# Delta layer: unscaled q and k with the logarithms of their lengths in the exponents, a rearranged inverse, a shorter recurrence and one turning stage

**Profile.** How to read it: one execution, slowest core, us unless ns; L and a number is a source line. 1 busy time by engine, 2 the same in 40 slices (tenths; PEclk the granted TensorE clock), 3 DMA queues, 4 the chain that set the end, 5 groups by cost and what they waited for, 6 DMA issues and landing times. The chain is left out here.

```text
span 2581.0 us, 42724 instructions
## 1 busy us (share of the span) xinstructions
PE 2109.1 (82%) x17078; PEld 1869.0 (72%) x17078; DVE 1679.0 (65%) x2786; ACT 936.9 (36%) x1379; POOL 145.2 (6%) x128
## 2 busy tenths in 40 slices
PE   5839669988556997897697786789976899999997
PEld 2839359977446996773677685789965677899996
DVE  2572768876776885673225566368999777666665
ACT  1300533423243342322223353344456333444443
POOL 1000000000000000530001050000000000000000
PEclk9965889998868999996769998899999999999998
DMA  5717158847024880411000001457700666555554
GB/s 181 277 30 172 35 221 323 306 159 276 21 99 164 319 316 27 138 58 65 3 1 5 4 1 75 172 179 230 218 27 3 213 214 220 206 181 194 181 194 140
DMA packets 167341, 377.55 MB, mean 146 GB/s; under 512 B 12521, under 2 KB 111593, under 8 KB 154985
## 3 DMA queue, kind: packets, MB, share of 16 engines
q1 hardware_dynamic: 157794, 365.48, 41.6%
q10 hardware_dynamic: 9360, 9.44, 1.0%
HBM read 363.87 MB, written 11.01 MB: 145 GB/s over the span
## 5 line engine op out<-in xcount | busy, mean ns | idle before, releaser
L1136 DVE TENSOR_TENSOR experts_v_lo<-experts_v,experts_v_hi 128x1024 fp32r<-128x1024 f32 x128 | 156.9, 1225 | 97.5 <-ACT experts_v_hi L1110 97.0
L1084 PE MATMUL experts_py<-experts_v_hi,experts_c_hi 128*128 128x512 f32 x512 | 204.3, 399 | 17.8 <-DVE experts_v_lo L1136 17.4
L1291 PE MATMUL ffn_pa<-all_h_hi,ffn_u_hi 128*128 128x256 f32 x704 | 198.9, 283 | 21.5 <-DVE ffn_u_lo L1350 21.5
L1110 ACT CAST experts_v_hi<-experts_v 128x1024 fp32r<-128x1024 f32 x128 | 134.3, 1049 | 220.5 <-PE experts_py L1088 110.7
L1085 PE MATMUL experts_py<-experts_v_lo,experts_c_hi 128*128 128x512 f32 x512 | 201.3, 393 | 0.0
L1292 PE MATMUL ffn_pa<-all_h_lo,ffn_u_hi 128*128 128x256 f32 x704 | 198.3, 282 | 0.0
L1293 PE MATMUL ffn_pa<-all_h_hi,ffn_u_lo 128*128 128x256 f32 x704 | 198.3, 282 | 0.0
L1088 PE MATMUL experts_py<-experts_v_hi,experts_c_lo 128*128 128x512 f32 x512 | 158.4, 391 | 0.0
L2752 PE MATMUL route_pa<-all_h_hi,route_u_hi 128*128 128x256 f32 x512 | 146.6, 286 | 8.8 <-DVE route_u_lo L2637 8.8
L1291 PEld LDWEIGHTS ffn_pa<-all_h_hi,ffn_u_hi 128*128 128x128 f32 x704 | 134.5, 191 | 23.5 <-DVE ffn_u_lo L1350 21.9
L1070 PE MATMUL experts_pa<-all_h_hi,experts_u_hi 128*128 128x256 f32 x512 | 145.3, 284 | 2.0 <-DVE experts_u_lo L1131 2.0
(11 more groups left out here) (576 smaller groups left out, 6006.9 us busy)
## 6 DMA issues: line engine op xcount, KB each, us to landing
experts_v<-in_peer_v SPq DMA_DIRECT2D x128, 512.0 KB, 3.4
ffn_u<-in_ffn_columns SPq DMA_DIRECT2D x44, 1024.0 KB, 7.8
ffn_ada_w<-in_ada_w SPq DMA_DIRECT2D x36, 1024.0 KB, 5.6
route_u<-in_peer_u SPq DMA_DIRECT2D x64, 512.0 KB, 3.7
experts_u<-in_peer_u SPq DMA_DIRECT2D x64, 512.0 KB, 4.5
ffn_v<-in_ffn_rows SPq DMA_DIRECT2D x44, 512.0 KB, 8.3
proj_ada_w<-in_ada_w SPq DMA_DIRECT2D x12, 1024.0 KB, 5.7
proj_w<-in_diff_w_in SPq DMA_DIRECT2D x12, 1024.0 KB, 6.2
```

The lines of the kernel that those rows point to most:

```text
L1084: pe.matmul(py[:, 2 * t + n, :], c_hi[:, b, part], v_hi[:, b, cols], start=start, stop=False)
L1136: dve.tensor_tensor(v_lo[:, i % 2, :], v[:, i % 2, :], v_hi[:, i % 2, :].bitcast(F32), ALU.subtract).then_inc(v_split, 1)
L1291: pe.matmul(out, u_hi[:, b, cols], h_hi[:, c, :], start=(c == 0), stop=False)
```

**Starting point.**

| | before |
|---|---|
| median of 3 (range) | 2582.27 us (2579.41 to 2587.47) |
| profiled execution | 2582.78 us, its span 2581.0 us |
| busy share of the span | PE 82%, DVE 65%, ACT 36%, POOL 6% |
| delta layer's stages from `dnv` to `dnrec` | about 1160 to 1555 us of the span |

**Reference program.**

```python
q = _l2norm(qkv[0]) * (DN_HEAD_DIM ** -0.5)     # x * rsqrt(sum(x * x) + EPS)
k = _l2norm(qkv[1])
...
G = jnp.cumsum(g.astype(f32).reshape(B, H, n, C), axis=-1)
dmat = jnp.exp(jnp.where(incl, G[..., :, None] - G[..., None, :], -jnp.inf))
kb = k * beta[..., None]
a = jnp.where(strict, jnp.einsum('bhnid,bhnjd->bhnij', kb, k) * dmat, 0.0)
t = _unit_lower_inverse(a)
u = t @ (v * beta[..., None])
w = t @ (kb * jnp.exp(G)[..., None])
kd = k * jnp.exp(G[..., -1:] - G)[..., None]
gl = jnp.exp(G[..., -1])
...
v_new = u_c - jnp.einsum('bhck,bhkv->bhcv', w_c, s)
s_next = s * gl_c[..., None, None] + jnp.einsum('bhck,bhcv->bhkv', kd_c, v_new)
o_c = jnp.einsum('bhck,bhkv->bhcv', qg_c, s) + jnp.einsum('bhij,bhjv->bhiv', qa_c, v_new)
```

**Patch.**

`delta_unit` goes; q and k stay as the convolution leaves them. The sums of squares of k are taken by VectorE from the turned k, those of q by ScalarE and TensorE, all inside `dngate`; minus half their logarithm is added to the exponents, and the result is used for the decay rows and for the factors `k_scale`, `q_scale` and `exp_rest`. `dnk` joins `dnv` in one stage. `dngate` turns ten blocks padded with zeros to 128 columns in place of eight of 32, so the products of the rows in `dnmat` contract over 128 partitions in place of 32; the selectors are made from the identity by VectorE and ScalarE in place of GpSimd, and the products of a unit are put ahead of the exponent sums that use them. `dninv` turns each system by eight 128x128 transposes in place of 24 64x64 products, keeps I + Y of all heads in place of a sum in VectorE, has one buffer of powers in place of two, and drops GpSimd. `dnrec` leaves out the products with a zero state in its first four jobs and the state's update in its last four.

```diff
-def delta_unit(nc, k, q_t, k_t):
...
+def delta_gates(nc, k, ins, h_t, q_t, k_tok, dg):
...
+            pe.wait_ge(q_squared, 1)
+            for t in range(TT):
+                for h in range(DN_HEADS):
+                    at = t * DN_HEADS + h
+                    last = pe.matmul(pq[:, at:at + 1], square_q[:, h, t * P:(t + 1) * P], k["ones"][:, 0:1], start=True,
+                                     stop=True)
+            last.then_inc(q_summed, 1)
...
+            pe.wait_ge(parts_ready, 2)
+            for n, (t, v) in enumerate(turns):
+                last = pe.transpose(pr[:, n // 4, n % 4 * P:(n % 4 + 1) * P],
+                                    parts[:, t, v].rearrange("p a n -> p (a n)").bitcast(F32), k["ident"][:])
             last.then_inc(turned, 1)
...
+            act.activation(square_q[:], q_t, ACT.Square).then_inc(q_squared, 1)
...
+            act.activation(parts[:].rearrange("p t v a n -> p (t v a n)"), zero[:].broadcast_to([P, TILES * 3 * P]),
+                           ACT.Copy, scale=0.0).then_inc(zeroed, 1)
...
+            act.wait_ge(made, 2)
+            act.wait_ge(q_summed, 1)
+            act.activation(log_q[:].rearrange("p t h -> p (t h)"), pq[:, 0:TT * DN_HEADS], ACT.Ln, bias=eps[:, 1:2],
+                           scale=float(P)).then_inc(norm_logged, 1)
+            act.wait_ge(k_summed, TILES)
+            act.activation(sum_k[:], sum_k[:], ACT.Ln, bias=eps[:, 0:1]).then_inc(norm_logged, 1)
...
+            act.activation(k_scale[:], to_go[:, :, 1, :], ACT.Exp).then_inc(exps, 1)
+            act.activation(q_scale[:], to_go[:, 0:TT, 2, :], ACT.Exp).then_inc(exps, 1)
             act.wait_ge(rest_ready, 1)
-            for v in (exp_g, exp_rest, exp_last):
-                act.activation(v[:], v[:], ACT.Exp).then_inc(exps, 1)
+            act.activation(exp_last[:].rearrange("p t n -> p (t n)"), pl[:, 0:TILES * DH], ACT.Exp).then_inc(exps, 1)
+            act.activation(exp_rest[:], exp_rest[:], ACT.Exp).then_inc(exps, 1)
...
+            for t in range(TILES):
+                sq = square_k[:, t % 2]
+                step(dve.tensor_tensor(sq, k_tok[:, t], k_tok[:, t], ALU.mult))
+                dve.tensor_reduce(sum_k[:, t], sq.rearrange("p (h d) -> p h d", h=DN_HEADS), AX.X, ALU.add
+                                  ).then_inc(k_summed, 1)
...
+            dve.wait_ge(norm_logged, 2)
+            step(dve.tensor_tensor(low_b[:], low_b[:], e[:, :, 0:DH], ALU.subtract))
...
+            step(dve.tensor_tensor(low_b[:], low_b[:], len_k[:], ALU.add))
...
+            dve.tensor_tensor(to_go[:, :, 0], so_far, len_k[:], ALU.subtract).then_inc(go_ready, 1)
+            dve.tensor_tensor(to_go[:, :, 1], so_far, low_b[:], ALU.add).then_inc(go_ready, 1)
+            dve.tensor_tensor(to_go[:, 0:TT, 2], so_far[:, 0:TT], len_q[:], ALU.add).then_inc(go_ready, 1)
...
-            step(dve.tensor_copy(rows[:].rearrange("n (a b) v s -> n a (b v s)", a=2), pr[0:2 * DH]))
+            dve.wait_ge(exps, 4)
+            for v, n in ((0, 4), (1, 4), (2, len(turns) - 8)):
+                step(dve.tensor_copy(rows[:, 4 * v:4 * v + n, :], pr[:, v, 0:n * P].rearrange("p (n s) -> p n s", n=n)))
...
 def delta_matrices(nc, k, dg, q_t, k_t, at_m, qd):
...
-        @block.gpsimd
-        def _(pool):
-            pool.memset(wide[:], 1.0).then_inc(sel_made, 1)
...
+            gram(0)
+            gram(1)
+            pe.wait_ge(mask_ready, 3)
...
+                if u >= 1 and u + 1 < len(units) and j == (done_by[u - 1] + done_by[u]) // 2:
+                    gram(u + 1)
...
-                    pe.matmul(four[:, :, m, :], rows[:, t, 0, :], minus[:, head:head + 2, :], start=False, stop=False)
+                    pe.matmul(four[:, :, m, :], rows[:, row_of(t, 0), :], minus[:, head:head + 2, :], start=False, stop=False)
...
-            dve.wait_ge(sel_made, 3)
-            dve.tensor_scalar(sel[:], wide[:], 1.0, None, ALU.subtract).then_inc(sel_ready, 1)
-            dve.tensor_scalar(minus[:], wide[:], -1.0, 1.0, ALU.mult, ALU.add).then_inc(sel_ready, 1)
+            dve.tensor_tensor(pick[:], k["ident"][:, 0:DH], k["ident"][:, DH:2 * DH], ALU.add).then_inc(sel_made, 1)
+            dve.wait_ge(sel_made, 1)
+            dve.tensor_copy(sel[:], pick[:].unsqueeze(2).broadcast_to([P, DH, P])).then_inc(sel_ready, 1)
...
+            act.activation(minus[:], pick[:].unsqueeze(2).broadcast_to([P, DH, P]), ACT.Copy, scale=-1.0
+                           ).then_inc(sel_ready, 1)
...
 def delta_inverse(nc, k, at_m):
...
+                    for h in range(DN_HEADS):
+                        last = pe.transpose(pxy[:, d, h // 4, h % 4 * P:(h % 4 + 1) * P], m[:, h, :], k["ident"][:])
+                    last.then_inc(squared[d], 1)
...
+                    act.copy(y_full[:, d], pxy[:, d].rearrange("p m (h n) -> p (m h) n", h=4)).then_inc(copied[d], 1)
...
+                    act.wait_ge(squared[d], 7 * g + 2 + phase)
+                    act.copy(xy[:, d, 0:4], powers(d)[:, 0:4]).then_inc(copied[d], 1)
+                    act.wait_ge(yi_ready[d], 10 * g + 2 * phase + 1)
+                    act.copy(xy[:, d, 4:8], powers(d)[:, 4:8]).then_inc(copied[d], 1)
...
-                        dve.tensor_copy(xy[:, phase % 2, d, 4:8, parts], powers(d)[:, 4:8, parts]
-                                        ).then_inc(xy_ready[d][1], 1)
-                        dve.wait_ge(xy_ready[d][1], 5 * g + phase + 1)
-                        dve.tensor_tensor(yi[:, phase % 2, d], xy[:, phase % 2, d, 4:8, 1, :], wide_eye, ALU.add
+                    if phase == 0:
+                        for half in halves:
+                            last = dve.scalar_tensor_tensor(
+                                s[half, d], m[half, :, half], -1.0,
+                                eye[half].unsqueeze(1).broadcast_to([BLK, DN_HEADS, BLK]), ALU.mult, ALU.add)
+                        last.then_inc(s_ready[d], 1)
+                    dve.wait_ge(squared[d], 7 * g + 2 + phase)
+                    for n, heads in enumerate((slice(4, 8), slice(0, 4))):
+                        if n and phase < levels - 1:
+                            dve.wait_ge(copied[d], 11 * g + 2 + 2 * phase)
+                        dve.tensor_tensor(yi[:, d, (phase + 1) % 2, heads, :], powers(d)[:, heads, 1, :],
+                                          eye[:].unsqueeze(1).broadcast_to([P, 4, BLK]), ALU.add
                                           ).then_inc(yi_ready[d], 1)
...
+                        dve.tensor_copy(s[:, d].rearrange("p (m h) n -> p m h n", m=2), sums(d)
+                                        ).then_inc(s_ready[d], 1)
...
 def delta_recurrence(nc, k, dg, q_t, k_t, k_tok, v_tok, inv_t, qd, o):
...
+    FIRST, LAST = 4, n_jobs - 4
...
+                right = (bv if i < FIRST else rhs)[:, i % 2]
...
+                if i < LAST:
+                    pe.wait_ge(kd_ready, i + 1)
+                    if i >= 2:
+                        pe.wait_ge(state_ready, i - 1)
+                    for h in range(4):
+                        last = pe.matmul(psu[:, i % 2, h * P:(h + 1) * P], kd[:, i % 2, h, :], vn[:, i % 2, h, :],
+                                         start=True, stop=True)
...
-                if i < n_jobs:
+                if FIRST <= i < n_jobs:
                     recall(i)
...
-            pool.memset(state[:], 0.0).then_inc(zeroed, 1)
-            pool.memset(o, 0.0).then_inc(zeroed, 1)
-            pool.wait_ge(zeroed, 2)
-            for i, (t, d, g) in enumerate(jobs):
+            for i, (t, d, g) in enumerate(jobs[:LAST]):
...
+                if i < FIRST:
+                    dve.wait_ge(updated, i + 1)
+                    dve.tensor_copy(state[:, d, g], four(psu[:, i % 2, :])).then_inc(state_ready, 1)
...
 def delta_layer(nc, k, ins, mod, modc, free):
...
-                turn_back(nc, k, "dnv", v_t, v_tok)
-                delta_unit(nc, k, q_t, k_t)
+                k_tok = free[:, 0:TILES * D].rearrange("p (t d) -> p t d", t=TILES)
+                turn_back(nc, k, "dnv", [(v_t, v_tok), (k_halves, k_tok)])
                 project(nc, k, "dngp", h_t[:, :, 0:S], chunked(ins["dn_w_gate"], D), out=gate)
-                delta_gates(nc, k, ins, h_t, dg)
-            k_tok = free[:, 0:TILES * D].rearrange("p (t d) -> p t d", t=TILES)
-            turn_back(nc, k, "dnk", k_halves, k_tok)
+                delta_gates(nc, k, ins, h_t, q_t, k_tok, dg)
```

More of the change, by code:

```diff
@@ L1789, in delta_gates @@
-def delta_gates(nc, k, ins, h_t, dg):
-    beta, g_sum, exp_g, exp_rest, exp_last, rows = (dg[n] for n in (
-        "beta", "g_sum", "exp_g", "exp_rest", "exp_last", "rows"))
+def delta_gates(nc, k, ins, h_t, q_t, k_tok, dg):
+    beta, k_scale, q_scale, exp_rest, exp_last, rows = (dg[n] for n in (
+        "beta", "k_scale", "q_scale", "exp_rest", "exp_last", "rows"))
     wide = [P, TILES, DH]
@@ L1801, in delta_gates @@
         low_b = st.sb("low_b", wide)
-        sums_to_go = st.sb("sums_to_go", [P, TILES, 2, DH])
```

(190 more changed lines are left out.)

267 lines of the change are left out of this document (74 added, 193 removed).

**Outcome.** The edit saved 3.5% of the run time.

The changed kernel took 2492.14 us (median of 4, 2489.95 to 2503.65) beside 2583.45 us for the kernel before (median of 4): a ratio of 0.9652, 95% interval [0.9623, 0.9682], 91 us less. The forecast was 2515 us, range 2500 to 2532. The profiled execution took 2503.65 us (span 2501.9); the other executions took 2490 to 2492, so its trace accounts for less than the medians.

A forecast was written before the change was run, and what follows sets the result against it. It took the changed part as a chain of short stages with hardly any DMA, so stage losses leave the end too; 42 - 3 + 2 + 8 + 8 + 4 + 5 + 1 = 67 us gave 2515 us, likely range 2500 to 2532.

The forecast's parts named there:

- the clock of the matrix stage: Matrix stage's 24 products: full-height contractions and grams ahead put part at the higher clock, 8 us saved, least certain term.
- unit-length stage: Between the last copy of turned v and the last scaling of k: about 42 us go whole.
- merged turning: Turnings of v and k: one turning stage in place of two saves about 2 us.
- The matrix stage's head: Matrix stage before its first product: selectors from VectorE and ScalarE and grams ahead take 8 us off.
- The gates: Gate stage: squares and logarithms fall mostly under load and first products; 3 us added for longer chain and ten turnings.
- The inverse: Inverse stage: fewer turning products help, serial copies of the powers hurt; 1 us saved.
- The feared lock-step of the two directions: Inverse without second powers buffer: directions wait for each other, 40 steps take 2 us more each, 80 us, 2595 us.
- The recurrence: Recurrence: 4 us from GpSimd's memsets at its start, 5 us counted from four recalls and four updates left out.

**Why the time fell further than the forecast.**

The time fell by 91 us where 67 were forecast; in the traces the stages lost 83.0, and 14 of the 16 us that were missed there lie in one term, the one for the clock of the matrix stage. The two large causes of the whole gain are the removed unit-length stage, which with the merged turning gave 44 us, and the height of the products in the matrix stage: zeros alone, which raise it from 32 partitions to 128, took the kernel before from 2589.33 to 2555.9 us.

**The unit-length stage: right within some us.** It was priced by its span, 42 us, and the merged turning at 2 more. The traces show 54.3 us of turnings and unit length before and 10.2 after, 44.1 less. With the stage put back alone the changed kernel took 36.5 us more: its turning ended 38.9 us later, and its inverse was 4.4 us shorter at a higher clock. So a serial stage with a barrier at both ends and hardly any other work beside it was worth its span within 6 us here.

**The matrix stage's head: right in size.** The forecast took 8 us off the time ahead of VectorE's first product, for selectors without GpSimd and for the grams (the products of keys) ahead; it lost 8.0 (15.5 to 7.5). With the grams put back at the start of their units the head was 8.8 us and the whole kernel unchanged (2494.37 beside 2495.74 us), so only some 1.3 us of it are the grams' and the rest, by difference, that of GpSimd's selectors.

**The matrix stage's clock: the step that failed.** The forecast saw a granted clock of 0.6 in that slice, expected products of full height to put part of the stage at the higher clock, and gave this 8 us. The direction and its reason held; the size did not, and a second effect of the height stood in no term. Measured behind the head: 22.4 us (50.6 to 28.2), the whole stretch at 1.00, which is 2.4 GHz, in place of 1.2 and 2.4 by turns. That the height of the products is the cause is shown from both sides. With the products cut back to 32 partitions the changed kernel's stage grew from 35.8 to 53.0 us and the kernel from 2495.74 to 2515.15. With nothing but zeros added up to 128 partitions the kernel before fell from 2589.33 to 2555.9 us, its stage from 66.1 to 41.2. The groups of TensorE's instructions show the same products at both clocks: line, operation, tile (partitions by columns of the weights), shape, count, busy us, mean ns. Before, 1327 to 1347 us:

```profile
L1961 PE MATMUL dnmat_pexp<-dnmat_minus,dna_rows 32*128 32x256 f32 x15 | 6.0, 488 | 0.0
L1958 PE MATMUL dnmat_pexp<-dnmat_masks,dnmat_eye 128*128 128x512 f32 x7 | 5.5, 786 | 0.0
```

After, 1269 to 1282 us:

```profile
L1938 PE MATMUL dnmat_pexp<-dnmat_masks,dnmat_eye 128*128 128x512 f32 x8 | 3.4, 426 | 0.0
...
L1941 PE MATMUL dnmat_pexp<-dnmat_minus,dna_rows 128*128 128x256 f32 x16 | 3.2, 280 | 0.0
```

The mask product has 128 partitions in both kernels and still fell from 786 to 426 ns: the clock lies under all the products, not only under the padded ones. TensorE was busy for 18.81 of 20.23 us at 0.50 before, and for 24.23 of 28.21 us at 1.00 after, so the share of busy time does not tell the two apart. The rows that did were in the trace beforehand: tile `32*128` in a stretch at half clock with TensorE nearly always busy. The same kernel had another such stretch: in its unit-length stage TensorE ran products over 8 partitions alone from 1196 to 1209 us, busy for 12.43 of 13.00 us, at 0.50, and products over 128 partitions from 1178 to 1185 us, busy for 6.92 of 7.00, at 1.00. So a mixture of heights is not needed for the low clock.

The clock is not the whole of it. Each tile of exponents takes one mask product and four of the rows, and at one and the same clock of 1.00 these follow each other more slowly where the heights differ. TensorE (PE) and its loads of weights (PEld), the kernel before:

```profile
1306.46 0.19 PEld L1958 LDWEIGHTS dnmat_pexp<-dnmat_masks,dnmat_eye 128*128 128x128 f32 x1
1306.46 0.50 PE L1958 MATMUL dnmat_pexp<-dnmat_masks,dnmat_eye 128*128 128x512 f32 x1
...
1306.89 0.29 PEld L1961 LDWEIGHTS dnmat_pexp<-dnmat_minus,dna_rows 32*128 32x128 f32 x2 [0.25 <-issue]
1306.89 0.50 PE L1961 MATMUL dnmat_pexp<-dnmat_minus,dna_rows 32*128 32x256 f32 x2
...
1307.55 0.50 PE L1958 MATMUL dnmat_pexp<-dnmat_masks,dnmat_eye 128*128 128x512 f32 x1
```

And the changed kernel:

```profile
1278.87 0.19 PEld L1938 LDWEIGHTS dnmat_pexp<-dnmat_masks,dnmat_eye 128*128 128x128 f32 x1
1278.98 0.39 PE L1938 MATMUL dnmat_pexp<-dnmat_masks,dnmat_eye 128*128 128x512 f32 x1
1278.99 0.41 PEld L1941 LDWEIGHTS dnmat_pexp<-dnmat_minus,dna_rows 128*128 128x128 f32 x2
...
1279.21 0.40 PE L1941 MATMUL dnmat_pexp<-dnmat_minus,dna_rows 128*128 128x256 f32 x2
...
1279.68 0.39 PE L1938 MATMUL dnmat_pexp<-dnmat_masks,dnmat_eye 128*128 128x512 f32 x1
```

From one mask product to the next it is 1.09 us before and 0.70 after. At 0.50 it was 1.87 us in the kernel before (1295.83 to 1297.70) and 1.42 with the padding alone (1291.91 to 1293.33). With equal heights the loads of weights begin 0.11 and 0.22 us ahead of their products; where the height changes from one product to the next, load and product begin together. By an estimate from these rows, 24 tiles at 0.39 to 0.45 us each, some 9 to 11 of the 24.6 us that the padding alone took off behind the head (50.6 to 26.0) come from the closer sequence, and the other 14 to 15 from the clock, which is nearly twice the 8 us of the forecast. Why the loads begin late, no run takes apart.

The Trainium skill, page "TensorE: Matmul & The Clock Gate", section "Why this matters for your kernels", says of small contractions that a single product over 32 rows takes the same time as one over 128. The trace agrees for a single product at an equal clock: at 0.50 one of 256 columns took 0.41 us over 32 partitions in the matrix stage and 0.41 us over 128 in the gate projection. Carried over to the stage, the rule would have left the kernel before at about 2589 us with the padding alone; it took 2555.9, as the clock and the sequence changed and not the single product. The same page, section "Part 1: The HAM clock gate", has a clock that is low by default and that the array's activity releases. The traces agree with a clock that follows what the array does: with TensorE busy in both, the matrix stage ended at 0.50 with products over 32 partitions among the others, and at 1.00 with products over 128 alone.

**The gates: under-priced.** The forecast added 3 us for the squares and logarithms; the stage grew by 6.5 (33.4 to 39.9). VectorE's squares of k did hide under the load, ending at 1219 us while TensorE's first products ran to 1227. The squares of q did not. Their sums are 16 products of one column that each load 128 columns of weights, and they run behind the first products, on the chain. The groups of TensorE in the gate stage of the changed kernel show their size, and the timeline of ScalarE, VectorE and TensorE what follows them:

```profile
L1780 PE MATMUL dngate_pq<-all_ones,dngate_square_q 128*128 128x1 f32 x32 | 7.0, 352 | 0.0
```

```profile
1233.77 1.28 ACT L1811 ACT_TABLE_LOAD   x1 [5.10 <-PE dngate_pq L1780]
...
1235.45 0.30 ACT L1816 ACTIVATE dngate_e<-dngate_e 128x128 f32<-128x128 f32 x1
1235.86 0.23 DVE L1852 TENSOR_TENSOR dngate_a<-dngate_a,dngate_e 128x64 f32<-128x64 f32 x1 [5.92 <-ACT dngate_e L1816]
...
1236.39 3.58 PE L1787 MATMUL dngate_pg<-dngate_a,main_incl 128*128 128x8 f32 x16 [2.70 <-DVE dngate_a L1853]
```

ScalarE's logarithm of the gates stands behind the one of q in its stream, and so does the table load of 1.28 us ahead of both, so VectorE waits 5.92 us for it, where it waited 0.47 in the kernel before. Moving the gates' logarithm ahead of q's was not tried; TensorE is busy with the sums until 1233.7 us and then stands idle for 2.70 us before its next product, which by this trace is the most that it could give.

**The inverse: under-priced.** The forecast counted 1 us saved, fewer turning products against serial copies. It lost 5.1 us in the first trace (139.2 to 134.1) and took 128.4 us, 10.8 less than before, in a run with only the grams put back, where its clock was 1.00 throughout. With the old inverse put back the stage took 140.3 us, beside 133.8 in a second run of the changed kernel, at a clock no lower than there. The feared lock-step of the two directions, which was to cost 80 us with one buffer of powers in place of two, did not come. Which part of the new inverse saves the time was not taken apart.

**The recurrence: close.** 9 us were forecast, 10.3 came: no memsets ahead of the first products, and products left out in eight of the 16 jobs.

**What stays open.** The stages add up to 83.0 us, the medians differ by 91 in the first set of executions and 87 in the second. The first profiled execution of the changed kernel was some 11 us slower than its other executions, and 3.9 us of this show outside the stages: the rest of the program took 2191.8 us there and 2187.9 before. In the second profiled execution, of 2498.55 us, the rest took 2186.9 us, and the stages lost 83.2. In both, the end of the inverse and the head of the recurrence have stretches at a low clock (0.69 and 0.62, 0.71 and 0.59), and other runs had 1.00 at the inverse's end. Where the last 4 to 8 us between the stages and the medians lie, no trace of a quicker execution of this very kernel shows.

**To carry to other kernels.**

Where a stretch shows TensorE busy and the granted clock at half, look at the tile shapes of its products: if they use few partitions, pad them with zeros before reordering anything, since here the padding alone took 25 us off a 66 us stage, and putting the grams back in their old order changed nothing. Compare the starts of the products at an equal clock as well, since not all of that gain was the clock. A serial stage between two barriers can be priced by its span, here right within 6 us of 42. What replaces it should be checked for products that join the chain of the stage it moves into, and for the order in ScalarE's stream: here a logarithm that VectorE waited for stood behind one that waited for products of 7.0 us.

**What was not expected of the hardware.**

Partitions that hold zeros raised the clock like others: products over 128 partitions, 96 of them zero, ran at a granted clock of 1.00, the same products over 32 at 0.50 to 0.78 by stretches, with TensorE busy in both. Height alone does not do it, though: the 16 products of one column over 128 partitions, without a gap between them, ran at 0.50. Nor are these cheap for their size in float32: 16 of them, two instructions each, took 7.0 us. At an equal clock, too, products over 32 partitions between products over 128 took longer in sequence (1.09 us beside 0.70 for five at 1.00), though a single one was as quick (0.41 us for 256 columns at 0.50, over 32 as over 128). And the clock near a stage's end differs between executions of kernels with the same inverse: over its last 14.4 us it was 0.71 in a run of the changed kernel and 1.00 with the unit-length stage put back, and the inverse took 133.8 and 129.4 us.
